# Shared keys and values with the tokens stationary and the weights split, the second layer's queries ahead of them, and a ring of 14 raw blocks

## The chip, the cores and the metric

The kernel runs on the 8 cores of one Trainium2 chip, all with the same program and the same weights; the cores differ in the tokens that they take. Each core has TensorE (PE, with its weight loads as PEld), VectorE (DVE), ScalarE (ACT), GpSimd (POOL) and SyncE (SP, which here only issues transfers), an on-chip memory of 128 partitions, and 8 accumulator banks of 128 x 512 float32 that PE writes. The metric is the device time of the slowest core in microseconds, lower is better.

## The reference

Two request groups (a prompt of 512 frames, and 64 frames of a running stream with 512 cached ones) go through one mLSTM layer with its feed-forward, then shared keys and values are made once, then one layer of stick-breaking attention with its feed-forward. What matters here:

```python
f, conv_rows = conv_ffn(x, g_ffn_norm[l], w_ffn_up[l], w_ffn_conv[l], b_ffn_conv[l], w_ffn_down[l], conv0[l])
x = x + f
if l == N_A_LAYERS - 1:
    kv = rmsnorm(x, g_kv_norm) @ w_kv            # keys: columns 0..1023, values: 1024..2047
    k_new, v_new = ...
# second layer
q = rmsnorm(x, g_mix_norm[l]) @ w_sb_q[j]
att = stick_breaking_attention(q, k_all, v_all)
x = x + att @ w_sb_o[j]
```

All of it is float32, with D = 1024, 8 heads of 128, and 128 token positions per core from the feed-forward on.

## The kernel before

**Stages.** A run of kind A is the mLSTM layer, its feed-forward (`ffn`) and the shared keys; a run of kind B is the queries, values, attention, output projection and second feed-forward. One A and one B make the short path (`FAST_RUNS` = 2), and only that runs here; six more runs stand behind a branch on `flag`.

**Weights.** All weights come as blocks of 128 x 1024 float32 (512 KB), in the order in which PE wants them. SP issues one transfer per block (`load_blocks`, L557) into a ring of `NRAW` = 13 slots, `wraw`. Before it issues block b it waits until slot b - 13 is free. There are 196 blocks in the two runs: 98 up to the end of the first feed-forward, then 8 of keys (`wka`), 8 of queries (`wqb`), 8 of values (`wva`), 8 of the output projection (`wob`) and 66 of the second feed-forward (44 `up`, 22 `down`).

**Two ways to multiply.** A *plain* block is used as float32 straight from `wraw`, and its slot is free once PE is done with it. A *split* block is first cut in two: ACT writes the rounded high half `whi` (L1076, type fp32r), DVE the rest `wlo` (L1370), in 4 slots (`NSP`). PE then takes three fp32r products in place of one float32 product: high x high, high x low, low x high. The raw slot is free as soon as `wlo` is written. Both engines split in the order of use (`split_until`), and each entry stands at a fixed place of that engine's program. In the kernel before, the mLSTM projections, all `up` blocks and half of the `down` blocks are split; `wka`, `wqb`, `wva`, `wob` and `wout` are plain.

**The stage between the feed-forwards.** When x is complete, ACT scales it by the gain of the keys' norm into `xn` (L1106). PE multiplies the keys with 128 x 128 pieces of the weights against `xn` as the 128 columns (L924 and L665: 32 products of 128 columns for 4 blocks), sums the squares (L639), and goes on with the other half of the keys. The result has the head dimension on the partitions, and DVE writes it times the inverse root into `kT` (L1672). Then come the queries in the same form from `xq` (L665, 64 products), the first half of the values with `xn` stationary and 512 columns of weights (`values`, L690, 8 products), the scores (L965), the second half of the values (L690), the sums (L981, L986) and the weighted values (L996). ACT and DVE turn scores into `sp` while PE makes the second half of the values.

**The last feed-forward.** Its group g has 4 `up` blocks into a bank U(g). ACT copies U(g) to `tok` (L1137), PE turns it (L717), DVE convolves, ACT applies gelu. In ACT's program some splits of later blocks stand ahead of the copy of U(g).

Of the kernel before, what the change touches and what calls it, by code (L numbers as in the profile page):

```python
# [5 lines left out]
P = 128  # L6
# [64 lines left out]
OFF_VA = OFF_KA + H  # L71
OFF_QB, OFF_VB, OFF_OB, OFF_FFNB = 0, 8, 16, 24
NB = OFF_FFNB + len(FFN_BLOCKS)
NRAW, NSP = 13, 4
# [19 lines left out]
def blocks_of(r):  # L94

    if RUNS[r][0] == "B":
        return NB
    return OFF_VA if paired(r) else OFF_VA + H

# [15 lines left out]
def plan():  # L115
# [4 lines left out]
    for r, (kind, ws) in enumerate(RUNS):  # L120
# [60 lines left out]
        if kind == "A":  # L181
# [36 lines left out]
            new("ka", 0, full=False), new("yT", 1), goes_on(3), filled("ka", 0), ends("ka", 0)  # L218
            new("ms", 2)
            four("ka", 1)  # L220
            new("rv")
            if not paired(r):
                values()
        else:
            tiles = key_tiles(ws)
            four("qb", 0), four("qb", 1)
# [29 lines left out]
def splits(kind, o):  # L256

    if kind == "A" and OFF_K <= o < OFF_OUT:
        return True
    at = o - (OFF_FFN if kind == "A" else OFF_FFNB)  # L260
    return 0 <= at < len(FFN_BLOCKS) and ffn_block_splits(FFN_BLOCKS[at])


def split_order():

    out = {}
    for r, (kind, _) in enumerate(RUNS):
        for o in range(FIRST[r + 1] - FIRST[r]):
            if splits(kind, o):
                out[FIRST[r] + o] = len(out)  # L270
    return out
# [6 lines left out]
class Norms:  # L278


    def __init__(self):
        self.norm, self.stat, self.squares = {}, {}, {}
        for r, (kind, _) in enumerate(RUNS):
            self.norm[r, 2 if kind == "A" else 0] = len(self.norm)
# [42 lines left out]
def build(nc, A, O):  # L327
    ctx = ExitStack()
    with ctx:
# [15 lines left out]
        x, xn = sb("x", [P, KT, W]), sb("xn", [P, KT, W])  # L345
# [80 lines left out]
        yst = sb("yst", [P, 8], scope=tail)  # L426
        tail.close()
# [22 lines left out]
        xn_ready = sem("xn_ready")  # L450
# [53 lines left out]
        def block_src(r, o):  # L504

            if RUNS[r][0] == "A":
# [12 lines left out]
                if o < OFF_VA:  # L519
                    return A["wka"][o - OFF_KA], D  # L520
                return A["wva"][o - OFF_VA], D
            if o < OFF_VB:
                return A["wqb"][o], D
            if not RUNS[r][1]:
                if o < OFF_OB:
                    return A["wva"][o - OFF_VB], D
            elif o < OFF_OB:
                return A["wva"][o - OFF_VB], D
# [81 lines left out]
        def _(pe):  # L610
# [69 lines left out]

            def values(r, b, parts=(0, 1)):

                for c in parts:
                    out = take(USE[r, "va", c])
                    for g in range(4):
                        at = b + 4 * c + g
                        ready(at)
                        for kk in range(2):
                            k = 2 * g + kk
                            ins = mm(out, xn[:, k, :], wraw[:, at % NRAW, kk * 512:(kk + 1) * 512], start=(k == 0),  # L690
                                     stop=(k == KT - 1))
                        ins.then_inc(out_full if g == 3 else w_used, 1)
# [79 lines left out]
            def run_a(r, ws):  # L772
# [65 lines left out]
                def own_tokens(b, u):  # L838

                    out = take(u)  # L840
                    for g in range(4):
                        ready(b + g)
                        for kk in range(2):
                            k = 2 * g + kk
                            hi, lo = halves(b + g, slice(kk * 512, (kk + 1) * 512))
                            mm(out, xhl[:, 3, k, 0, :], hi, start=(k == 0), stop=False)
                            mm(out, xhl[:, 3, k, 0, :], lo, start=False, stop=False)
                            ins = mm(out, xhl[:, 3, k, 1, :], hi, start=False, stop=(k == KT - 1))
                        ins.then_inc(out_full if g == 3 else w_used, 1)
# [65 lines left out]
                out = take(USE[r, "ka", 0])  # L915
                for half in range(2):
                    for j in range(4):
                        b = b0 + OFF_KA + j
                        if not half:
                            ready(b)  # L920
                        for k in range(4 * half, 4 * half + 4):
                            if j == 0:
                                pe.wait_ge(xn_ready, KT * NORMS.norm[r, 2] + k + 1)
                            ins = mm(out[:, j * W:(j + 1) * W], wraw[:, b % NRAW, k * P:(k + 1) * P], xn[:, k, :],  # L924
                                     start=(j == k == 0), stop=(j == 3 and k == KT - 1))
                        if half:
                            ins.then_inc(out_full if j == 3 else w_used, 1)
                        elif j == 0:
                            y_turned(r, 1)
                stats(r, 2, 0, KT)  # L930
                four_blocks(b0 + OFF_KA + 4, USE[r, "ka", 1], xn)
                roots_by_tokens(USE[r, "rv"], NORMS.stat[r, 2], 1)
                if not paired(r):
                    values(r, b0 + OFF_VA)

            def run_b(r, general):
                b0, n, tiles = FIRST[r], B_NO[r], key_tiles(general)
                nq = NORMS.norm[r, 0]
                kts = len(tiles)
                four_blocks(b0 + OFF_QB, USE[r, "qb", 0], xq, wait=lambda k: pe.wait_ge(xn_ready, KT * nq + k + 1))  # L940
                four_blocks(b0 + OFF_QB + 4, USE[r, "qb", 1], xq)
# [1114 lines left out]
```

## Time and profile before

| | us |
|---|---|
| three runs | 424.42, 425.67, 425.98 |
| median | 425.67 |
| the profiled execution, its own time | 428.33 |
| its span, slowest core (6) | 426.4 |
| spans of the eight cores | 421.0 to 426.4 |
| PE, DVE, ACT busy on core 6 | 408.6, 283.0, 245.6 |
| weight blocks moved, one core | 196 of 512 KB |

The profile is one execution, seen from its slowest core. The page gives busy times and the chain of work that ended last; the trace behind it gives each instruction's start and end, what ended each wait, the granted clock of PE as a share of 2.4 GHz, and what the 16 transfer engines moved in any stretch. A float32 product shows as two matmul records, so that 64 products are 128 records.

### The profile page before, as it was taken

The page shows a single profiled execution, that of the slowest core. Times are in us where ns is not written, and L with a number is a line of the kernel's source. Part 1 is how long each engine was busy: PE and PEld are TensorE (multiplying, and loading weights), DVE is VectorE, ACT ScalarE, POOL GpSimd, SP SyncE. Part 2 cuts the span into 40 slices and gives each one's busy share as a digit, 9 for nine tenths or more (in the row PEclk, how much of TensorE's full clock was granted, in tenths as well). Part 3 has the DMA queues.
Part 4 walks back from the last instruction along what each step waited for, and adds up shares of the span by engine and source line. Part 5 has one row for each costly group of instructions (what it writes and reads, how often), then busy time and mean ns, then how long its engine had stood idle before and what let it go on. Part 6 is the DMA issues. An engine that isn't in the chain of part 4 may idle for free.

```text
span 426.4 us, 5754 instructions; the slowest of 8 cores (421.0 to 426.4 us)
## 1 busy us (share of the span) xinstructions
PE 408.6 (96%) x2037; PEld 320.6 (75%) x2037; DVE 283.0 (66%) x521; ACT 245.6 (58%) x397; POOL 13.1 (3%) x32
## 2 busy tenths in 40 slices
PE   5999999999999989999999999999999999999973
PEld 5776878888899767777776799668987776777741
DVE  5765646249585899998997111045669989999742
ACT  3674446174846867777664540055576777677632
POOL 3200010000000000000001000000000000000000
PEclk9899999999999999999999999999999999999988
DMA  7999648455658999999999999997999899999911
GB/s 173 319 311 314 222 118 221 115 151 143 194 154 262 290 327 277 329 332 338 309 328 326 333 272 299 327 315 244 229 286 310 285 299 330 339 335 296 290 60 55
DMA packets 32484, 111.48 MB, mean 261 GB/s; under 512 B 3864, under 2 KB 5160, under 8 KB 32448
## 3 DMA queue, kind: packets, MB, share of 16 engines
q1 hardware_dynamic: 30848, 106.25, 80.4%
q0 software_dynamic: 1600, 4.79, 3.6%
q8 instruction: 18, 0.29, 0.3%
q14 instruction: 18, 0.15, 0.1%
HBM read 109.14 MB, written 1.89 MB: 260 GB/s over the span
## 4 chain that ended last, share of the span: by engine, by line
PE 85%; DMA 5%; DVE 4%; ACT 3%; issue 2%; SPq 0%; ACTq 0%; DVEq 0%
PE banks L665 12%; PE banks L728 8%; PE banks L707 7%; PE banks L709 7%; PE banks L708 7%; PE banks L787 5%; PE banks L789 5%; PE banks L788 5%; DMA wraw<-in_down 4%; PE banks L690 3%; PE banks L717 2%; PE banks L730 2%; PE banks L732 2%; PE banks L731 2%; ACT whi L1076 2%; PE banks L924 2%
## 5 line engine op out<-in xcount | busy, mean ns | idle before, releaser
L1370 DVE TENSOR_TENSOR wlo<-wraw,whi 128x1024 fp32r<-128x1024 f32 x133 | 158.9, 1221 | 37.8 <-ACT whi L1076 34.9
L1076 ACT ACTIVATE whi<-wraw 128x1024 fp32r<-128x1024 f32 x133 | 138.7, 1052 | 63.5 <-PE banks L709 38.2
L707 PE MATMUL banks<-whi,xf 128*128 128x512 f32 x176 | 77.1, 438 | 0.4 <-DVE wlo L1370 0.4
L709 PE MATMUL banks<-whi,xf 128*128 128x512 f32 x176 | 69.8, 396 | 0.0
L708 PE MATMUL banks<-wlo,xf 128*128 128x512 f32 x176 | 69.7, 396 | 0.0
L728 PE MATMUL banks<-wraw,hid 128*128 128x512 f32 x88 | 43.3, 611 | 0.0
L787 PE MATMUL banks<-whi,xhl 128*128 128x512 f32 x96 | 39.3, 409 | 3.2 <-DVE wlo L1382 3.2
L707 PEld LDWEIGHTS banks<-whi,xf 128*128 128x128 f32 x176 | 33.2, 189 | 11.9 <-issue 5.1
L708 PEld LDWEIGHTS banks<-wlo,xf 128*128 128x128 f32 x176 | 33.2, 189 | 10.7 <-issue 3.8
L709 PEld LDWEIGHTS banks<-whi,xf 128*128 128x128 f32 x176 | 33.1, 188 | 8.1
L788 PE MATMUL banks<-wlo,xhl 128*128 128x512 f32 x96 | 38.4, 400 | 0.0
L789 PE MATMUL banks<-whi,xhl 128*128 128x512 f32 x96 | 38.4, 400 | 0.0
L787 PEld LDWEIGHTS banks<-whi,xhl 128*128 128x128 f32 x96 | 18.4, 192 | 8.1 <-issue 3.6
L728 PEld LDWEIGHTS banks<-wraw,hid 128*128 128x128 f32 x88 | 15.8, 197 | 10.3 <-issue 9.6
L1127 ACT ACTIVATE gel<-acc,par 128x128 f32<-128x128 f32 x44 | 15.0, 388 | 12.8 <-DVE acc L1450 12.8
L788 PEld LDWEIGHTS banks<-wlo,xhl 128*128 128x128 f32 x96 | 18.4, 192 | 4.6 <-issue 0.2
L789 PEld LDWEIGHTS banks<-whi,xhl 128*128 128x128 f32 x96 | 18.3, 191 | 4.5
L730 PE MATMUL banks<-whi,hb 128*128 128x512 f32 x44 | 20.3, 460 | 1.2 <-DVE wlo L1370 0.7
L1137 ACT ACTIVATE tok<-banks,rstd 128x512 f32<-128x512 f32 x22 | 15.1, 685 | 5.6 <-PE banks L709 5.5
L732 PE MATMUL banks<-whi,hb 128*128 128x512 f32 x44 | 17.6, 399 | 0.0
L731 PE MATMUL banks<-wlo,hb 128*128 128x512 f32 x44 | 17.4, 394 | 0.0
L1290 ACT ACTIVATE za<-zc 128x256 f32<-128x256 f32 (+1 forms) x4 | 2.0, 516 | 26.4 <-DVE zc L1709 26.4
(236 smaller groups left out, 576.4 us busy)
## 6 DMA issues: line engine op xcount, KB each, us to landing
wraw<-in_up SPq DMA_DIRECT2D x88, 512.0 KB, 9.6
wraw<-in_down SPq DMA_DIRECT2D x44, 512.0 KB, 12.0
wraw<-in_wv SPq DMA_DIRECT2D x8, 512.0 KB, 21.7
wraw<-in_wo SPq DMA_DIRECT2D x8, 512.0 KB, 4.9
wraw<-in_wout SPq DMA_DIRECT2D x8, 512.0 KB, 4.0
wraw<-in_wka SPq DMA_DIRECT2D x8, 512.0 KB, 14.1
wraw<-in_wqb SPq DMA_DIRECT2D x8, 512.0 KB, 15.4
wraw<-in_wva SPq DMA_DIRECT2D x8, 512.0 KB, 15.5
```

Source lines behind the costliest of these rows:

```text
L665: ins = mm(out, wraw[:, b % NRAW, k * P:(k + 1) * P], src[:, k0 + k, :], start=(first and k == 0), stop=(last and k == n - 1))
L707: mm(out, xf[:, i, 0, :], hi, start=(i == 0), stop=False)
L708: mm(out, xf[:, i, 0, :], lo, start=False, stop=False)
L709: ins = mm(out, xf[:, i, 1, :], hi, start=False, stop=(i == KT - 1))
L728: return mm(y[c], hid[:, g % 3, 1, :], wraw[:, b % NRAW, cols], start=False, stop=(f == FT - 1))
L730: mm(y[c], hb[:, g % 3, 0, :], hi, start=first, stop=False)
L732: return mm(y[c], hb[:, g % 3, 1, :], hi, start=False, stop=False)
L787: mm(outs[t], xhl[:, t, k, 0, :], hi, start=(k == 0), stop=False)
L788: mm(outs[t], xhl[:, t, k, 0, :], lo, start=False, stop=False)
L789: ins = mm(outs[t], xhl[:, t, k, 1, :], hi, start=False, stop=(k == KT - 1))
L1076: a(whi[:, s % NSP, :], wraw[:, c % NRAW, :], ACT.Copy).then_inc(w_high, 1)
L1370: v.tensor_tensor(wlo[:, s % NSP, :], wraw[:, c % NRAW, :], fb(whi[:, s % NSP, :]), ALU.subtract).then_inc(w_split, 1)
```

## The change

- The second layer's queries are made first, in the place and form that the first half of the keys had (their scaled x goes to `xq` there), and their blocks come first in the ring.
- Keys and values are made with the tokens stationary (`by_tokens`): x is scaled and split into `xk` (8 copies on ACT, 8 subtractions on DVE), the 16 blocks of `wka` and `wva` are split, and PE takes three fp32r products of 512 columns per 128 rows of weights: 24 per 4 blocks.
- The keys then lie with tokens on the partitions, so ACT copies them to `tok` and PE turns them (8 transposes) before DVE writes `kT`.
- `NRAW` is 14, and the old tile `xn` is gone.
- In the paths behind the branch the same is done; GpSimd waits there for the values too.

```diff
-NRAW, NSP = 13, 4
+NRAW, NSP = 14, 4
...
+            def by_tokens(b, u, halves_of_x, wait=None):
+
+                out = take(u)
+                for g in range(4):
+                    ready(b + g)
+                    for kk in range(2):
+                        k = 2 * g + kk
+                        if wait is not None:
+                            wait(k)
+                        hi, lo = halves(b + g, slice(kk * 512, (kk + 1) * 512))
+                        mm(out, halves_of_x(k, 0), hi, start=(k == 0), stop=False)
+                        mm(out, halves_of_x(k, 0), lo, start=False, stop=False)
+                        ins = mm(out, halves_of_x(k, 1), hi, start=False, stop=(k == KT - 1))
+                    ins.then_inc(out_full if g == 3 else w_used, 1)
+
             def values(r, b, parts=(0, 1)):
 
                 for c in parts:
-                    out = take(USE[r, "va", c])
...
+                    by_tokens(b + 4 * c, USE[r, "va", c], lambda k, e: xk[:, k, e, :])
...
+                for c in range(2):
+                    by_tokens(b0 + ka_at(r) + 4 * c, USE[r, "ka", c], lambda k, e: xk[:, k, e, :],
+                              wait=None if c else (lambda k: pe.wait_ge(xk_ready, KT * n + k + 1)))
+                roots_by_tokens(USE[r, "rv"], NORMS.stat[r, 2], 1)
+                for c in range(2):
+                    copied(pe, USE[r, "ka", c])
+                    out = take(USE[r, "kT", c])
                     for j in range(4):
+                        ins = tr(out[:, j * W:(j + 1) * W], tok[:, c, j * P:(j + 1) * P], ident[:, :])
+                    ins.then_inc(out_full, 1)
...
+                for m in range(KT):
+                    a(xk[:, m, 0, :], x[:, m, :], ACT.Copy, scale=par[:, C_KV + m:C_KV + m + 1]).then_inc(xk_high, 1)
+                sk = SPLIT[b0 + ka_at(r)]
+                split_until(sk + 1)
                 inverse_root(USE[r, "ms", 2], W)
...
+                split_until(sk + H)
+                for c in range(2):
+                    u = USE[r, "ka", c]
+                    full(act, u)
+                    freed(a(tok[:, c, :], bank(u), ACT.Copy), u)
+                    split_until(sk + H + 3 + c)
...
+                for m in range(KT):
+                    dve.wait_ge(xk_high, KT * n + m + 1)
+                    v.scalar_tensor_tensor(out=xk[:, m, 1, :], in0=x[:, m, :], scalar=par[:, C_KV + m:C_KV + m + 1],
+                                           in1=fb(xk[:, m, 0, :]), op0=ALU.mult, op1=ALU.subtract).then_inc(xk_ready, 1)
+                sk = SPLIT[b0 + ka_at(r)]
+                split_until(sk + 1)
                 refine(stat[2], USE[r, "ms", 2], W)
...
             def run_b(r, general):
                 n, tiles = B_NO[r], key_tiles(general)
                 kts, zb = len(tiles), z_base(r)
+                split_until(SPLIT[FIRST[r] + OFF_VB] + H)
```

PE between the feed-forwards, before: the second half of the keys, the norm's root, the queries, the values around the scores.

```order
L665 MATMUL banks<-xn,wraw 128x128 x32
L656 MATMUL banks<-ident,rstd 128x8
L665 MATMUL banks<-xq,wraw 128x128 x64
L690 MATMUL banks<-wraw,xn 128x512 x8
L965 MATMUL banks<-qb,kc 128x64 x4
L965 MATMUL banks<-qb,kT 128x128 x4
L965 MATMUL banks<-qb,kc 128x64 x4
L965 MATMUL banks<-qb,kT 128x128 x4
L690 MATMUL banks<-wraw,xn 128x512 x8
```

The same place after the change (L700 to L702 is one trio out of 16 for the keys, then 8 for each half of the values).

```order
L674 MATMUL banks<-xq,wraw 128x128 x32
L700 MATMUL banks<-whi,xk 128x512
L701 MATMUL banks<-wlo,xk 128x512
L702 MATMUL banks<-whi,xk 128x512
...
L665 MATMUL banks<-ident,rstd 128x8
L950 MATMUL banks<-ident,tok 128x128 x8
L700 MATMUL banks<-whi,xk 128x512
...
L981 MATMUL banks<-qb,kc 128x64 x4
L981 MATMUL banks<-qb,kT 128x128 x4
```

The 64 products of the queries and 16 of the values give way to 96 products of 512 columns and 8 transposes; the scores stand where they stood, with half of the values on either side.

DVE in the same stretch, before: the inverse root, the keys, the queries, then the masked scores.

```order
L1405 TENSOR_TENSOR rstd<-nr,rstd_t 128x128
L1672 TENSOR_TENSOR kT<-banks,rstd 128x512 x2
L1675 COPY rv<-banks 128x1
L1691 SCALAR_TENSOR_TENSOR qb<-banks,rstd 128x512 x2
L1709 TENSOR_TENSOR zc<-banks,masks 128x256
```

And after, from the same root to the same masked scores.

```order
L1427 TENSOR_TENSOR rstd<-nr,rstd_t 128x128
L1701 SCALAR_TENSOR_TENSOR qb<-banks,rstd 128x512
L1392 TENSOR_TENSOR wlo<-wraw,whi 128x1024 x3
L1701 SCALAR_TENSOR_TENSOR qb<-banks,rstd 128x512
L1392 TENSOR_TENSOR wlo<-wraw,whi 128x1024 x7
L1712 COPY rv<-banks 128x1
L1716 TENSOR_TENSOR kT<-banks,rstd 128x512 x2
L1392 TENSOR_TENSOR wlo<-wraw,whi 128x1024 x5
L1748 TENSOR_TENSOR zc<-banks,masks 128x256
```

The last five splits of value blocks now stand ahead of the masked scores.

SP's loads and what each waits for, before: `wob` and the first of `up` wait for PE to be done with plain blocks.

```order
L557 DMA wraw<-in_wob 128x1024 [waits out_full]
L557 DMA wraw<-in_wob 128x1024 [waits w_used] x3
L557 DMA wraw<-in_up 128x1024 [waits out_full]
L557 DMA wraw<-in_up 128x1024 [waits w_used] x3
L557 DMA wraw<-in_up 128x1024 [waits out_full] x8
```

And after the change.

```order
L566 DMA wraw<-in_wva 128x1024 [waits out_full]
L566 DMA wraw<-in_wva 128x1024 [waits w_split] x2
L566 DMA wraw<-in_wob 128x1024 [waits w_split] x8
L566 DMA wraw<-in_up 128x1024 [waits w_split] x6
L566 DMA wraw<-in_up 128x1024 [waits out_full] x6
```

The fourteen loads of `wob` and the first `up` blocks in these rows now wait for DVE's splits of keys and values; the next six wait for PE's plain products, which from here on are those of the output projection.

## Rows read from the trace of the kernel before

**Rows 1.** Spans and mean granted clock of three cores.

```profile
core 2: 424.3 us, clock 0.986
core 3: 421.0 us, clock 0.992
...
core 6: 426.4 us, clock 0.988
```

**Rows 2.** The chain that ended last, core 6, 236:300: start, us, what.

```profile
248.57 7.15 PE banks L665 x64
...
255.87 14.49 PE banks L665 x128
270.36 6.87 PE banks L690 x16
277.23 3.57 PE banks L965 x32
280.80 6.87 PE banks L690 x16
```

**Rows 3.** The same chain, 365:392, in the last feed-forward.

```profile
379.00 0.44 PE banks L717 x4
...
386.09 0.23 PE banks L707
386.32 0.24 PE banks L708
...
388.20 0.44 PE banks L717 x4
```

**Rows 4.** The page's groups: line, engine, operation, shapes, count, busy, mean ns, idle before.

```profile
L1370 DVE TENSOR_TENSOR wlo<-wraw,whi 128x1024 fp32r<-128x1024 f32 x133 | 158.9, 1221 | 37.8 <-ACT whi L1076 34.9
L1076 ACT ACTIVATE whi<-wraw 128x1024 fp32r<-128x1024 f32 x133 | 138.7, 1052 | 63.5 <-PE banks L709 38.2
```

**Rows 5.** Stretches of core 6: PE, PEld, DVE, ACT, POOL busy; clock, DMA share, GB/s.

```profile
240.00:280.00 40.00, 40.00 (x312) 36.03 (x313) 5.85 (x13) 9.10 (x26) 0.55 (x1) 1.00 1.01 304
...
296.50:310.30 13.80, 13.80 (x126) 13.80 (x125) 8.59 (x18) 7.13 (x18) 0.00 (x0) 1.00 0.87 207
350.00:392.00 42.00, 42.00 (x175) 30.81 (x174) 37.81 (x73) 28.68 (x41) 0.00 (x0) 1.00 0.99 328
408.79:413.38 4.59, 4.59 (x11) 2.63 (x12) 3.78 (x11) 0.83 (x3) 0.54 (x1) 0.63 0.03 10
```

**Rows 6.** Loads issued in 240:280: KB each, median us from issue to landing.

```profile
wraw<-in_wva SPq DMA_DIRECT2D x8, 512.0 KB, 15.5
```

**Rows 7.** The same for loads issued in 296.5:310.3.

```profile
wraw<-in_up SPq DMA_DIRECT2D x7, 512.0 KB, 6.1
```

**Rows 8.** DVE's timeline around the scores: start, us, what, idle before it.

```profile
278.17 0.42 DVE L1709 TENSOR_TENSOR zc<-banks,masks 128x256 f32<-128x256 f32 x1 [7.08 <-PE banks L965]
...
284.62 1.21 DVE L1719 SCALAR_TENSOR_TENSOR za<-zc,za 128x256 f32<-128x256 f32 x2 [1.55 <-ACT za L1294]
```

**Rows 9.** ACT's timeline, core 6, at the end of the last feed-forward.

```profile
407.10 1.06 ACT L1076 ACTIVATE whi<-wraw 128x1024 fp32r<-128x1024 f32 x1 [1.87 <-DMA wraw<-in_down]
408.06 0.67 ACT L1137 ACTIVATE tok<-banks,rstd 128x512 f32<-128x512 f32 x1
```

**Rows 10.** PE's timeline at that place, core 6.

```profile
405.01 0.39 PE L730 MATMUL banks<-whi,hb 128*128 128x512 f32 x1
...
408.79 0.93 PE L717 MATMUL banks<-ident,tok 128*128 128x128 f32 x4 [2.21 <-ACT tok L1137]
...
412.14 0.94 PE L730 MATMUL banks<-whi,hb 128*128 128x512 f32 x1
```

**Rows 11.** The same three instructions of PE on core 3.

```profile
403.81 0.39 PE L730 MATMUL banks<-whi,hb 128*128 128x512 f32 x1
...
405.22 0.60 PE L717 MATMUL banks<-ident,tok 128*128 128x128 f32 x4
...
406.97 0.80 PE L730 MATMUL banks<-whi,hb 128*128 128x512 f32 x1
```

More of the change, by code:

```diff
@@ L217, in plan @@
             ffn(1)
[L218 to L221, printed above, removed]
+            if paired(r):
+                new("qb", 0, full=False), new("yT", 1), goes_on(3), filled("qb", 0), ends("qb", 0)
+                new("ms", 2)
+                four("qb", 1)
+            else:
+                new("yT", 1), new("ms", 2)
+            four("ka", 0), four("ka", 1)
+            new("rv"), new("kT", 0), new("kT", 1)
             if not paired(r):
@@ L253, with splits @@
 FIRST, USE, WHERE, RELEASE, FILL = plan()
[L256 to L260, printed above, removed]
+def splits(r, o):
+    if RUNS[r][0] == "A":
+        if OFF_K <= o < OFF_OUT or o >= ka_at(r):
+            return True
+        at = o - OFF_FFN
+    else:
+        if o < OFF_OB:
+            return True
+        at = o - OFF_FFNB
     return 0 <= at < len(FFN_BLOCKS) and ffn_block_splits(FFN_BLOCKS[at])
@@ L266, in split_order @@
     out = {}
-    for r, (kind, _) in enumerate(RUNS):
+    for r in range(len(RUNS)):
         for o in range(FIRST[r + 1] - FIRST[r]):
-            if splits(kind, o):
+            if splits(r, o):
                 out[FIRST[r] + o] = len(out)
@@ L281, in __init__ @@
     def __init__(self):
[L282 removed]
+        self.stat, self.squares = {}, {}
         for r, (kind, _) in enumerate(RUNS):
[L284 removed]
             for k in range(3 if kind == "A" else 1):
@@ L426, in build @@
         yst = sb("yst", [P, 8], scope=tail)
+        xk = sb("xk", [P, KT, 2, W], F32R, tail)
         tail.close()
@@ L838, in own_tokens @@
                 def own_tokens(b, u):
[L840 to L849, printed above, removed]
+                    by_tokens(b, u, lambda k, e: xhl[:, 3, k, e, :])
                 def queries_turned():
@@ L914, in run_a @@
                 ffn(r, b0 + OFF_FFN, 1, y)
-                out = take(USE[r, "ka", 0])
-                for half in range(2):
-                    for j in range(4):
[L918 to L929, printed above, removed]
@@ L930, in run_a @@
-                stats(r, 2, 0, KT)
-                four_blocks(b0 + OFF_KA + 4, USE[r, "ka", 1], xn)
-                roots_by_tokens(USE[r, "rv"], NORMS.stat[r, 2], 1)
+                if paired(r):
+                    out = take(USE[r, "qb", 0])
+                    for half in range(2):
+                        for j in range(4):
+                            b = b0 + OFF_KA + j
+                            if not half:
+                                ready(b)
+                            for k in range(4 * half, 4 * half + 4):
+                                if j == 0:
+                                    pe.wait_ge(xq_ready, KT * B_NO[r + 1] + k + 1)
+                                ins = mm(out[:, j * W:(j + 1) * W], wraw[:, b % NRAW, k * P:(k + 1) * P], xq[:, k, :],
+                                         start=(j == k == 0), stop=(j == 3 and k == KT - 1))
+                            if half:
+                                ins.then_inc(out_full if j == 3 else w_used, 1)
+                            elif j == 0:
+                                y_turned(r, 1)
+                    stats(r, 2, 0, KT)
+                    four_blocks(b0 + OFF_KA + 4, USE[r, "qb", 1], xq)
+                else:
+                    y_turned(r, 1)
+                    stats(r, 2, 0, KT)
@@ L1102, in inverse_root @@
                 a(nr[:, 0:width], nr[:, 0:width], ACT.Exp, scale=-0.5).then_inc(rstd_raw, 1)
-            def scaled(m, gain, dst):
-                a(dst[:, m, :], x[:, m, :], ACT.Copy, scale=par[:, gain + m:gain + m + 1]).then_inc(xn_ready, 1)
             def high_of_x(r, m, gain_):
@@ L1675, in run_a @@
                 freed(v.tensor_copy(rv[:, :], bank(u)[:, 0:1]), u)
+                for c in range(2):
+                    u = USE[r, "kT", c]
+                    full(dve, u)
+                    freed(v.tensor_tensor(kT[:, 4 * c:4 * c + 4, :], by_heads(bank(u)), spread_roots(4), ALU.mult), u)
+                if not paired(r):
+                    split_until(sk + 2 * H)
                 if not paired(r):
@@ L1687, in run_b @@
                 kts, zb = len(tiles), z_base(r)
-                for c in range(2):
-                    u = USE[r, "qb", c]
-                    full(dve, u)
-                    freed(v.scalar_tensor_tensor(out=qb[:, 4 * c:4 * c + 4, :], in0=by_heads(bank(u)), scalar=DH ** -0.5,
-                                                 in1=spread_roots(4), op0=ALU.mult, op1=ALU.mult), u)
+                split_until(SPLIT[FIRST[r] + OFF_VB] + H)
                 def slot(g, k):
@@ L1849, in run_b @@
                     pool.wait_ge(spilled, 32 * EARLIER)
+                    for c in range(2):
+                        copied(pool, USE[r, "va", c])
                     for w in range(EARLIER):
```

74 lines of the change are left out of this document (33 added, 41 removed).

## The prediction

> **What bounds the kernel now.** I read the spans of the cores first, then the chain that ended last, then the stretches with their transfer rates, then both engines' timelines at the end. PE is busy 408.6 of 426.4 us, so in most places the end moves only if PE has less to do. In the stage between the feed-forwards the chain is PE alone: second half of the keys 7.15 us, queries 14.49, values 6.87, scores 3.57, values 6.87, piece behind piece [rows 2]. DVE is busy 5.85 us of 40 there and ACT 9.10 [rows 5]. A second bound stands right behind it: transfers. In 240:280 the transfer share is 1.01 and a block takes 15.5 us from issue to landing [rows 5, 6], in 350:392 it is 0.99 at 328 GB/s [rows 5]. A block of 524,288 bytes at 328 GB/s is 1.60 us, while PE's group of six blocks in the feed-forward takes 388.20 - 379.00 = 9.20 us, 1.53 a block [rows 3]. So in the feed-forward PE eats blocks slightly faster than they come, and lives on the lead of the ring. In 296.5:310.3, the output projection, it is the other way round: the rate is 207 GB/s and a load lands after 6.1 us [rows 5, 7], because each waits for a slot. Transfer time is wasted there.
>
> That lead runs out once, at the very end. On core 6 ACT waits 1.87 us for a `down` block, splits it at 407.10, and only then copies the last U (408.06), for which PE has waited 2.21 us [rows 9, 10]. Core 3 shows the same place without the wait. Against core 3, core 6 is 405.01 - 403.81 = 1.20 us late before it, 408.79 - 405.22 = 3.57 late at the transposes, 412.14 - 406.97 = 5.17 late behind them [rows 10, 11]. The wait cost 2.4 us, and 1.6 more went since PE, fast until then, ran at a granted share of 0.63 (between 1.2 and 2.4 GHz) in 408.79:413.38 [rows 5]. 4.0 us in all, on this core.
>
> **The change, part by part.**
> *Queries first.* They take over, instruction for instruction, the place and form of the keys (7.15 us for the second half, [rows 2]); their scaled x replaces `xn` one for one. Cost 0. What leaves is the old block of queries: minus 14.49 us.
>
> *Keys.* 48 fp32r products of 512 columns. Such products start 0.23 and 0.24 us apart in the feed-forward [rows 3]; I take 0.235, so 11.28 us. Behind them 8 transposes, 2 x 0.44 = 0.88 [rows 3], and a hand-over: the second four wait for ACT's copy of the second half, 0.67 us [rows 9]. The norm's small product and the first four transposes (0.44) lie under it. Not less than 0; not more than the copy plus one split queued ahead of it, 0.67 + 1.05 [rows 4, 9]. I take 0.4, near the copy less its cover. Keys together: plus 12.56.
>
> *Values.* Each half is 24 x 0.235 = 5.64 in place of 6.87 [rows 2, 3]: minus 1.23, twice, minus 2.46.
>
> *PE's sum:* -14.49 + 12.56 - 2.46 = -4.4 us; bounds -4.8 and -3.1 from the hand-over.
>
> *Splitting.* 16 blocks x 1.22 = 19.5 us more for DVE, x 1.05 = 16.8 for ACT [rows 4], and 16 small scalings between them. PE takes 6 x 0.235 = 1.41 us a block, so DVE keeps pace with 0.19 to spare, and both were nearly idle there [rows 5]. I cost it at nothing; the cover is that the first four blocks are split under the queries' second half. DVE's entries for queries and keys stand between these splits; if they made it late, PE would wait for a split, and what is late next is the keys' first or last block.
>
> *Splits ahead of the masked scores.* DVE now splits the last value block before it masks. That block's split slot is free when the first half of the values ends, so ACT 1.05 and DVE 1.22 put the mask 2.4 us behind the scores' first product, where it now is 278.17 - 277.23 = 0.94 behind [rows 2, 8]. Of this 1.5 us I carry 0.8 into the softplus chain, since the later tiles wait for PE's scores anyway. The last `sp` is ready at 285.83 now, 8.6 us behind the first score [rows 2, 8]; it would be 9.4. PE is through scores and values at 3.57 + 5.64 = 9.2, and needs the last `sp` only for the second half of the sums, about 1.3 later. So 0, bound 1.5 if the masks' whole delay came through.
>
> *Transfers.* The ring of 14 adds one block of lead, 1.6 us. And as keys and values are split, 14 loads wait for splits, not for PE, so the loads that stood idle in 296.5:310.3 are issued earlier: (1 - 207/328) x 13.8 = 5.1 us of transfer time come back [rows 5]. Together blocks can land 6.7 us earlier at the end, against PE 4.4 us earlier. The wait of 2.4 is then just covered: 6.7 - 4.4 = 2.3. So the tail should lose most of its 4.0 us on core 6. How much of that the slowest core shows is smaller. Core 2 ends at 424.3 [rows 1] with its own later start and next to no wait, and sets the end once core 6 is cured. And the median of the runs, 425.67, is 2.7 below the profiled execution's 428.33, which is 1.9 over its span; that hints at a smaller wait in a usual run. Bounds 0 and 4.0; I take 1.1, about half of the 2.1 between cores 6 and 2.
>
> The HBM Reference of the Trainium skill (Specifications) gives about 358 GB/s per core with both of a pair streaming, at which a block would take an estimated 1.46 us and the feed-forward would not outrun its loads; the trace's 328 GB/s decides here [rows 5].
>
> *Sum:* 428.33 - 4.4 - 1.1 = 422.8 for an execution like the profiled one, and 425.67 - 4.4 - 1.1 = **420.2** for the median.
>
> **The rivals.**
> *Everything comes through.* The slowest core of a usual run does have core 6's wait in full, and it goes: -4.4 - 4.0, 417.3. For it: the wait is caused by loads, and 6.7 us of load time come free. Against it: cores 2 and 3.
>
> *Hand-overs and splits take their share.* DVE has only 0.19 us a block to spare, its order mixes splits with queries and keys, the loads that feed it land with no surplus (15.5 us from issue, [rows 6]). The hand-over at its bound 1.7 in place of 0.4, and 1.5 at the masks, with no gain at the tail: -4.4 + 1.3 + 1.5 = -1.6, and part of the tail's 1.1: 423.0.
>
> *Loads set the end, and PE's gain is handed back.* Keys and values now want a block per 1.41 us where 304 GB/s gives one per 1.72 [rows 5]: 16 blocks fall 5 us further behind. If the eight cores, all loading without a pause, are each slower, the 5.1 us do not come back and only the ring's block remains: -1.6, 424.0. For it: share 1.01 in 240:280. Against: 6.1 us landings in the projection.
>
> *Slower than before.* One mechanism: the last value block lands late, DVE stands at its split with the masks queued behind it, ACT's softplus waits for the masks, and PE waits for `sp` before the sums, then runs at the lower clock. PE has 1.3 us of room. From there each microsecond of lateness costs one, and the clock adds what it did at 408.79, 1.6. It beats the gain of 5.5 once the block is 1.3 + 5.5 - 1.6 = 5.2 us late; at 8 us late it is 8 - 1.3 + 1.6 - 5.5 = 2.8 over: 428.5. The loads' 15.5 us show that a queue exists, but the block is issued early enough that I see no 5 us.
>
> That PE's clock falls after idle stretches between bursts is a rule of TensorE: Matmul & The Clock Gate in the Trainium skill (Why this matters for your kernels); by that rule, with which the 0.63 of [rows 5] agrees, every wait in the new stage would be dearer than its length.
>
> **How the numbers follow.** Forecast 420.2 (418.7 to 421.7): 0.50. Everything through, 417.3: 0.17. Hand-overs and splits, 423.0: 0.15. Loads, 424.0: 0.12. Slower, 428.5: 0.06. A difference below 0.5% (2.13 us, so 423.54 to 427.80) can't be told from none. The first two and most of the third are faster: 0.82 of chance with a little of the loads' case; within 0.5%: 0.13; slower: 0.05. The range 417.0 to 423.8 leaves out the slower case, about half or more of the loads' case, and a little below.
>
> **What would show it.** PE from the end of the queries to the end of the second values should take 11.3 + 1.3 + 5.6 + 3.6 + 5.6 = 27.4 us against 14.49 + 6.87 + 3.57 + 6.87 = 31.8. One gap of 0.2 to 0.6 us should stand at the second four transposes, none at the sums. Loads of the projection and of the first `up` blocks should be issued several us earlier against PE, at over 300 GB/s through the projection. At the end ACT should find its last `down` blocks landed, and PE's clock should stay at 1.00. Wrong would be: PE idle ahead of the keys' products or the sums, products over 0.24 us apart, a landing that still ends ACT's wait at the last U, or loads no faster in the projection than 207 GB/s.

## The result, and the profile after

| | before | after |
|---|---|---|
| median, us | 425.66 (4 runs) | 419.80 (4 runs, 419.17 to 420.13) |
| the profiled execution | 428.33 | 419.86 |
| spans of the eight cores | 421.0 to 426.4 | 415.6 to 418.1 |
| PE, DVE, ACT busy, slowest core | 408.6, 283.0, 245.6 | 402.5, 304.4, 263.1 |

The ratio is 0.9861, 95% interval 0.984 to 0.9881: 5.9 us, against 5.5 forecast. Here and below executions are left out in which the cores of one die ran at a lower granted clock than the others.

The spans of three cores, the slowest of them core 4:

```profile
core 0: 415.6 us, clock 0.994
...
core 4: 418.1 us, clock 0.987
...
core 7: 416.0 us, clock 0.997
```

The chain that ended last, core 4, with the columns of [rows 2]; the queries, the keys, the scores and the sums stand in it:

```profile
248.88 7.15 PE banks L674 x64
256.03 0.23 PE banks L700
...
267.19 0.15 PE banks L665
267.34 1.19 PE banks L950 x8
...
274.11 3.57 PE banks L981 x32
...
283.26 0.43 PE banks L997 x2
...
286.83 3.75 PE banks L1012 x32
```

From the end of the 7.15 us to the sums it is 283.26 - 256.03 = 27.23 us. The same stretch before held 0.15 of the norm's product ahead of the queries (255.87 less the end of the 7.15 at 255.72) and ran to 280.80 + 6.87 = 287.67 [rows 2], so 31.95. PE saved 4.7 us. The keys' 48 products took 267.19 - 256.03 = 11.16, that is 0.2325 each; the small product and the eight transposes 0.15 + 1.19 = 1.34; each half of the values 283.26 - (274.11 + 3.57) = 5.58.

What DVE and ACT split, as in [rows 4], each 16 more at the same mean:

```profile
L1392 DVE TENSOR_TENSOR wlo<-wraw,whi 128x1024 fp32r<-128x1024 f32 x149 | 178.3, 1221 | 40.5 <-ACT whi L1092 37.4
L1092 ACT ACTIVATE whi<-wraw 128x1024 fp32r<-128x1024 f32 x149 | 155.5, 1052 | 67.0 <-PE banks L725 38.3
```

DVE's timeline around the scores, to be laid beside [rows 8]: the last split, the masks, the last `sp`:

```profile
275.30 1.22 DVE L1392 TENSOR_TENSOR wlo<-wraw,whi 128x1024 fp32r<-128x1024 f32 x1 [0.17 <-ACT whi L1092]
276.44 2.66 DVE L1748 TENSOR_TENSOR zc<-banks,masks 128x256 f32<-128x256 f32 x4
...
282.58 1.21 DVE L1758 SCALAR_TENSOR_TENSOR za<-zc,za 128x256 f32<-128x256 f32 x2 [1.56 <-ACT za L1316]
```

The first score's product starts at 273.95 in PE's timeline. The masks start 276.44 - 273.95 = 2.5 us behind it, and the last `sp` is ready at 283.79, 9.8 behind it. Counted from the chain's 274.11, as the prediction counts, that is 2.3 and 9.7. PE has no idle time ahead of the sums.

Stretches of core 4, columns as in [rows 5]: the stage in two parts, the output projection, the last feed-forward, its end.

```profile
240.00:274.00 34.00, 33.92 (x224) 30.17 (x223) 23.73 (x33) 24.84 (x42) 0.55 (x1) 1.00 1.00 319
274.00:292.00 18.00, 17.86 (x115) 15.32 (x114) 11.12 (x22) 11.90 (x22) 0.53 (x1) 1.00 0.97 315
292.00:306.00 14.00, 14.00 (x128) 14.00 (x127) 8.59 (x18) 7.21 (x18) 0.00 (x0) 1.00 0.76 230
346.00:388.00 42.00, 42.00 (x175) 30.82 (x174) 37.80 (x72) 28.79 (x41) 0.00 (x0) 1.00 1.01 332
400.00:410.50 10.50, 10.50 (x38) 6.34 (x36) 5.47 (x15) 4.39 (x9) 0.54 (x1) 1.00 0.02 7
```

DVE is busy 23.73 of 34 us where it was 5.85 of 40, and PE still has 33.92 of 34. The projection moves 230 GB/s at a share of 0.76: the ring limits the loads there as it did before. At the end PE is busy 10.50 of 10.50 us at a clock of 1.00, where core 6 had 2.21 us of wait and 0.63 [rows 5, 10].

The loads that were issued in 255:277, columns as in [rows 6]; they find a full queue:

```profile
wraw<-in_wob SPq DMA_DIRECT2D x8, 512.0 KB, 13.5
wraw<-in_up SPq DMA_DIRECT2D x6, 512.0 KB, 16.3
```

And those issued in the projection, 292:306:

```profile
wraw<-in_up SPq DMA_DIRECT2D x6, 512.0 KB, 4.7
```

The end of the last feed-forward on ACT, beside [rows 9]:

```profile
399.46 1.07 ACT L1092 ACTIVATE whi<-wraw 128x1024 fp32r<-128x1024 f32 x1 [0.21 <-PE banks L725]
400.87 0.69 ACT L1149 ACTIVATE tok<-banks,rstd 128x512 f32<-128x512 f32 x1 [0.34 <-PE banks L725]
```

And on PE, beside [rows 10, 11]:

```profile
401.78 0.40 PE L748 MATMUL banks<-whi,hb 128*128 128x512 f32 x1
402.02 0.60 PE L733 MATMUL banks<-ident,tok 128*128 128x128 f32 x4
```

On this core ACT's last split ahead of the last U waits for PE, no longer for a transfer, and the last transposes follow their forerunner without a gap. PE has none there on any of the eight cores. From the start of the output projection to the end of the span the cores take 127.3 to 127.7 us (mean 127.4); before, they took 127.4 to 131.6 (mean 128.9), core 6 the longest, in an execution that was 2.7 us over the median. The `down` block that ACT splits ahead of the last U is the one to watch. Call the time from its landing to the start of its split the reserve. Before, the reserve was 0.02 us on every core (ACT stood waiting for it); after, it is 0.02 on core 6 and 0.5 to 1.6 on the others. Two blocks earlier the reserve went from 0.02 to 4.4 us to 4.9 to 6.9.

### The profile page after: what moved, and what is told of

Read it like the earlier page. It is cut to its first block, busy times and chain, and to the rows that moved or that the text cites. A ratio compares the mean times of both kernels' runs of the same rounds, so it can differ in the third digit from the quotient of the medians.

```text
span 418.1 us, 5705 instructions; the slowest of 8 cores (415.6 to 418.1 us)
## 1 busy us (share of the span) xinstructions
PE 402.5 (96%) x1981; PEld 318.6 (76%) x1981; DVE 304.4 (73%) x545; ACT 263.1 (63%) x415; POOL 13.1 (3%) x32
## 4 chain that ended last, share of the span: by engine, by line
PE 89%; DVE 4%; ACT 3%; DMA 1%; issue 1%; SPq 0%; ACTq 0%; DVEq 0%
PE banks L674 9%; PE banks L723 9%; PE banks L744 8%; PE banks L725 8%; PE banks L724 8%; PE banks L803 6%; PE banks L804 6%; PE banks L805 6%; PE banks L702 3%; PE banks L700 3%; PE banks L701 3%; PE banks L746 2%; PE banks L748 2%; PE banks L747 2%; PE banks L733 2%; ACT whi L1092 2%
## 5 line engine op out<-in xcount | busy, mean ns | idle before, releaser
L1392 DVE TENSOR_TENSOR wlo<-wraw,whi 128x1024 fp32r<-128x1024 f32 x149 | 178.3, 1221 | 40.5 <-ACT whi L1092 37.4
L1092 ACT ACTIVATE whi<-wraw 128x1024 fp32r<-128x1024 f32 x149 | 155.5, 1052 | 67.0 <-PE banks L725 38.3
L803 PE MATMUL banks<-whi,xhl 128*128 128x512 f32 x96 | 39.9, 415 | 3.1 <-DVE wlo L1404 3.1
L744 PE MATMUL banks<-wraw,hid 128*128 128x512 f32 x88 | 41.9, 593 | 0.0
L805 PE MATMUL banks<-whi,xhl 128*128 128x512 f32 x96 | 38.9, 405 | 0.0
L1122 ACT ACTIVATE xf<-x,par 128x128 fp32r<-128x128 f32 x16 | 6.4, 402 | 16.1 <-DVE x L1415 16.1
```

What stands on the lines that cost most here:

```text
L744: return mm(y[c], hid[:, g % 3, 1, :], wraw[:, b % NRAW, cols], start=False, stop=(f == FT - 1))
L803: mm(outs[t], xhl[:, t, k, 0, :], hi, start=(k == 0), stop=False)
L805: ins = mm(outs[t], xhl[:, t, k, 1, :], hi, start=False, stop=(k == KT - 1))
L1092: a(whi[:, s % NSP, :], wraw[:, c % NRAW, :], ACT.Copy).then_inc(w_high, 1)
L1392: v.tensor_tensor(wlo[:, s % NSP, :], wraw[:, c % NRAW, :], fb(whi[:, s % NSP, :]), ALU.subtract).then_inc(w_split, 1)
```

## The experiments

Each run stands beside the kernel before on the same chip, in three batches on two chips; the medians of the kernel before were 425.84, 425.98 and 425.58.

**The changed kernel again.** It is the basis for the others.

> The changed kernel once more, beside the three kernels that follow, for a pair of times from one chip. Expected 419.8 us (419.2 to 420.2), 5.9 us under the kernel before.

Measured 419.96 us (419.35 to 420.21), ratio 0.9846 (0.9817 to 0.9875).

**The ring at 13 and at 12**, the rest of the change kept.

```diff
-NRAW, NSP = 14, 4
+NRAW, NSP = 13, 4
```

> The changed kernel with a ring of 13 in place of 14. Every load may be issued one block later and, while transfers are saturated, lands 1.6 us later (524,288 bytes at about 330 GB/s). Theory (the fourteenth block only buys lead at the end): on the changed kernel ACT starts the last split but one 0.0 to 1.6 us after its block landed, and PE has about 1.4 us of other products between the last U and its transposes, so nearly all of the 1.6 us is hidden: 419.8 to 420.6 us. Rival (the fourteenth block carries the tail's part of the gain): the wait at the last U comes back as it was before, with its lower clock, 421.3 us or more.

> The changed kernel with a ring of 12. Two blocks of lead less than in the changed kernel, 3.2 us. Theory: the last blocks now land about 3.2 us later, 1.5 to 2 us after PE wants the turned U; PE waits that long and loses up to 1.6 us more to the lower clock: 421.5 to 423.5 us, with a wait of PE at the last transposes of 1 to 2.5 us in the trace. Rival (the lead in the last feed-forward is set by how early the shared stage's splits free their slots and not by the ring's size): within 0.5 us of the changed kernel.

With 13 slots 420.69 us, ratio 0.988 (0.9848 to 0.9912); with 12 slots 423.08, ratio 0.993 (0.9901 to 0.9959). Against 14 slots that is 0.7 us and 3.1. The 0.7 alone is within the scatter (420.00 to 422.48 with 13 slots), the 3.1 is not, and the traces show both. With 13, PE waits 0.7 to 1.6 us at the last transposes on four cores and 0.2 on two more; with 12, 0.4 to 3.8 us on all eight. From the start of the output projection to the end of the span the eight cores take 127.4 us in the mean with 14 slots, 128.3 with 13 and 130.3 with 12. The slowest core with 12 slots, ACT:

```profile
403.29 1.06 ACT L1092 ACTIVATE whi<-wraw 128x1024 fp32r<-128x1024 f32 x1 [1.44 <-DMA wraw<-in_down]
404.25 0.67 ACT L1149 ACTIVATE tok<-banks,rstd 128x512 f32<-128x512 f32 x1
```

PE on that core:

```profile
404.97 0.65 PE L733 MATMUL banks<-ident,tok 128*128 128x128 f32 x4 [3.75 <-ACT tok L1149]
```

And the stretch behind it:

```profile
404.00:410.00 6.00, 5.03 (x14) 2.77 (x14) 4.07 (x12) 2.42 (x7) 0.54 (x1) 0.72 0.02 8
```

This is the picture of [rows 9, 10] with its lower clock, so the wait depends on the ring, and PE's faster stage alone does not make it worse than it was: the changed kernel with the old ring of 13 waits at most 1.6 us where core 6 had waited 2.21. The medians agree: with 13 slots in both, the changed kernel is 425.84 - 420.69 = 5.2 us faster, PE's 4.7 and 0.5 more.

**The ring of 14 in the kernel before**, alone. The old tile `xn` moves to memory that is free in this path.

```diff
-NRAW, NSP = 13, 4
+NRAW, NSP = 14, 4
```

> The kernel before with a ring of 14 alone (its scaled x lies in another place, else nothing is changed). Theory: one block more of lead, 1.6 us, in the saturated last feed-forward; the last but two of the down blocks lands 1.6 us earlier, which takes most of the wait at the last U with its lower clock: 424.0 to 424.8 us, 0.9 to 1.6 under the kernel before. Rival (the transfers' rate and not the ring sets those landings, or a usual run has hardly any wait there): 425.3 to 425.9 us.

Measured 425.17 us beside 425.98, ratio 0.9976 (0.9961 to 0.9991), 0.8 us. PE waits at the last transposes on none of the eight cores, and from the projection on they take 127.4 to 127.7 us, as in the changed kernel. So the ring, not the stage, cures the tail; and what the cure is worth in the median is a fifth of the 4.0 us that core 6 showed.

**Who frees the fourteen slots.** SP waits for PE's use of the 16 shared blocks, not for their splits, with all else as changed.

```diff
-                    if b - NRAW in SPLIT:
+                    if b - NRAW in SPLIT and not (r < FAST_RUNS and SHARED <= b - NRAW < SHARED + 2 * H):
```

> The changed kernel, but the raw slots of the 16 blocks of keys and values are only taken as free when PE has used the block, not when it is split. It tells apart where the loads' lead at the end comes from. By the prediction's step (14 loads that waited for PE now wait for splits, which gives back 5.1 us of transfer time) the last blocks land up to 5 us later and the wait at the last U comes back: 422 to 424 us. Rival, from the trace after: the loads issued in 255:277 land only 13 to 17 us later, so transfers were saturated then and an issue 2.5 blocks later changes no landing; 419.6 to 420.2 us.

Measured 420.16 us (419.67 to 420.20), ratio 0.9847 (0.9818 to 0.9876): no difference. The loads issued in 255:277, as above for the changed kernel:

```profile
wraw<-in_wob SPq DMA_DIRECT2D x8, 512.0 KB, 9.4
...
wraw<-in_up SPq DMA_DIRECT2D x2, 512.0 KB, 10.9
```

They are issued up to 7 us later and land after 9.4 and 10.9 us in place of 13.5 and 16.3; on core 4 each lands within 1.1 us of its time in the changed kernel. The first load behind the shared slots, block 136, lands at 297.21 on core 4, and at 297.02 in the changed kernel. An earlier issue into a full queue gives nothing. This refutes the 5.1 us of the prediction.

**Values left plain**, keys split, ring 13: the values' part taken back alone, to be read against the changed kernel with 13 slots.

```diff
-                    by_tokens(b + 4 * c, USE[r, "va", c], lambda k, e: xk[:, k, e, :])
+                    out = take(USE[r, "va", c])
+                    for g in range(4):
...
+                            ins = mm(out, xn[:, k, :], wraw[:, at % NRAW, kk * 512:(kk + 1) * 512], start=(k == 0),
+                                     stop=(k == KT - 1))
```

> The changed kernel with the values as plain float32 products again, from their own scaled x (8 more small copies on ACT), and a ring of 13; keys and queries as changed. It prices the values' part: each half takes 6.87 us in place of 5.60, so plus 2.5 us on PE: 422.3 us if nothing else moves (421.9 to 422.7). Rival (the tail's gain hangs on the ring and on splitting the values too): the tail's 1.5 comes back as well, 423.5 us or more.

Measured 424.61 us (422.77 to 427.23), ratio 0.9972 (0.9947 to 0.9998), 3.9 over the changed kernel with 13 slots by the two ratios, which come from different chips. The chain's stage is 2.6 longer (two times 6.87 for 5.58). The remaining 1.3 us are less than the two intervals leave open. At the end four cores wait 0.4 to 2.4 us for the last U. The slowest of them, ACT:

```profile
404.57 1.06 ACT L1100 ACTIVATE whi<-wraw 128x1024 fp32r<-128x1024 f32 x1 [1.34 <-DMA wraw<-in_down]
```

and PE:

```profile
406.25 0.66 PE L741 MATMUL banks<-ident,tok 128*128 128x128 f32 x4 [2.43 <-ACT tok L1157]
```

But with 13 slots the changed kernel waits there too. From the projection on the eight cores take 128.2 us in the mean here and 128.3 there, and only the longest is longer, 130.2 for 129.1. The single executions spread over 4.5 us, so this run does not settle where the 1.3 come from.

**The wait taken out by order, not by the ring.** In the kernel before, ACT copies the last U ahead of the splits that had stood in front of it (both feed-forwards have this code).

```diff
-                    split_until(min(ahead + NSP + 3, end))
+                    if g != FG - 1:
+                        split_until(min(ahead + NSP + 3, end))
```

> The kernel before, where for the last group alone ACT copies the last U ahead of the two splits that stood before it. It takes the transfer's wait out of the way of the copy and changes nothing else. If the wait at the last U was the whole of the tail's part, the time falls by what the tail gave in the changed kernel, about 1.5 us: 424.0 to 424.6 us, and the trace shows PE's transposes of the last U without the 2.2 us of idle time. If the late block is needed soon after in any case, PE waits for its split in place of the copy, and less than 0.5 us is gained.

Measured 427.47 us, ratio 1.0034 (1.0019 to 1.0049): 1.5 us slower, a miss. ACT at the end, core 5:

```profile
406.26 0.69 ACT L1138 ACTIVATE tok<-banks,rstd 128x512 f32<-128x512 f32 x1 [2.57 <-PE banks L709]
406.85 1.99 ACT L1076 ACTIVATE whi<-wraw 128x1024 fp32r<-128x1024 f32 x2
408.75 0.29 ACT L1145 ACTIVATE hb<-hid 128x128 fp32r<-128x128 f32 x1
```

What PE waited for on this core, over the whole span (us, times, longest):

```profile
PE banks L730 <- DVE hb L1469: 2.6, 2, 1.8
```

The copy is early now, but the two splits stand in front of `hb` instead, and PE waits for that: 1.8 us in the first feed-forward, 0.9 in the last. Before, this wait was 0.5 in the first and nothing in the last, so 1.3 us of the added waiting stand in the first. From the projection on every core now takes 128.5 to 129.1 us, 128.8 in the mean; the kernel before took 128.9 in its profiled execution, which was a long one. So the last feed-forward shows no gain either. The order moved the wait to another operand; the ring took it away.

**The masks made later.** A spare tile is written 4 times, then 16 times, by DVE ahead of the masked scores.

```diff
+                if not general:
+                    for _ in range(16):
+                        own.link(v.memset(rstd_t[:, :], 0.0))
```

> The changed kernel with 4 writes of 128x512 zeros into a scratch tile on DVE, each waited for, ahead of the masked scores. It measures the room that the prediction's slower case rested on. Lateness is read from the trace (first masked score against the first score's product). Theory: PE needs the last softplus only for the second half of the sums, 1.0 us behind where it is ready now, so of a lateness d PE loses d - 1.0: for d of 1.6 to 2.4 us, 0.6 to 1.4 us, 420.4 to 421.2 us. Rival (the chain behind the sums has no room, each microsecond counts from the first): 421.4 to 422.2 us.

> The changed kernel with 16 writes of a spare tile on DVE ahead of the masked scores, the later form of the run with 4 of them. Four made the masks 2.6 us later and cost 2.0 us, 1.6 of it in waits of PE at the sums and the weighted values. 16 make them about 4 x 2.6 = 10.5 us later. The prediction's slower case (1.3 us of room, then one for one, and 1.6 us for the lower clock behind the wait) gives 420.0 + 10.5 - 1.3 + 1.6 = 430.8, with a granted clock well under 1.00 behind the sums. The rival is the same without the clock: 10.5 less the 0.6 that the run with 4 left uncharged, so 429.9 with the clock near 1.00. It tests as well where the loads get their pace: if the ring is the limit in the output projection, blocks of the last feed-forward land later by what PE lost, and ACT's reserve at the last down blocks stays as it was; if the loads had their own pace there, blocks land as in the unchanged kernel and the reserve grows by about 9 us, to 10 or more.

With 4: 421.99 us, ratio 0.9904 (0.9877 to 0.9931), 2.0 over the changed kernel, though on another chip. The traces say the same: from the first score to the output projection every core takes 18.5 us in place of 16.5. On core 1 the masks start 5.1 us behind the first score at 273.72, 2.6 later than unchanged:

```profile
278.84 2.67 DVE L1752 TENSOR_TENSOR zc<-banks,masks 128x256 f32<-128x256 f32 x4
```

PE's waits in 270:300 there:

```profile
PE banks L997 <- DVE za L1762: 1.2, 2, 0.8
PE banks L1012 <- DVE zc L1775: 0.3, 1, 0.3
```

PE's timeline there, the two halves of the sums and the weighted values:

```profile
283.50 0.70 PE L997 MATMUL banks<-za,neg_tri 128*128 128x256 f32 x2 [0.45 <-DVE za L1762]
...
286.26 0.70 PE L997 MATMUL banks<-za,neg_tri 128*128 128x256 f32 x2 [0.77 <-DVE za L1762]
...
288.59 0.46 PE L1012 MATMUL banks<-zc,vv 128*128 128x128 f32 x2 [0.34 <-DVE zc L1775]
```

The 2.6 us of lateness cost 2.0, so there were only 0.6 us to spare. The granted clock stays at 1.00. From the first sum to the weighted values it is 288.59 - 283.50 = 5.1 us in place of 3.7, since DVE hands over the two halves of `sp` 2.8 us apart and PE now stands waiting for the second. With 16: 432.98 us, ratio 1.0176 (1.016 to 1.0192), 13.0 over. On core 7 the masks start at 286.80, 10.5 us later than unchanged. PE's wait, and the stretch around it:

```profile
PE banks L997 <- DVE za L1762: 8.4, 1, 8.4
```

```profile
283.00:300.00 17.00, 8.52 (x30) 5.84 (x29) 11.51 (x25) 8.98 (x19) 0.53 (x1) 0.70 0.53 180
```

The same stretch on core 4:

```profile
283.00:300.00 17.00, 8.86 (x45) 6.80 (x46) 11.25 (x26) 9.46 (x19) 0.53 (x1) 0.80 0.46 161
```

On core 7, from the first sum to the weighted values, it is 297.95 - 291.44 = 6.5 us in place of 286.83 - 283.10 = 3.7: 2.8 us more, behind a wait of 8.4, at a granted clock of 0.70 over the stretch. Half of the 2.8 is not the clock's: the run with 4 writes took 5.1 us here at a clock of 1.00. The other 1.4 us go with the clock, which stood at 0.50 from 287.2 to 297.4 on this core, and another 0.2 go with it in the weighted values. On core 4, behind the same wait, it was back at 1.00 from 294.0, and the low clock cost 0.2 us in all. From the first score to the projection the cores take 26.6 to 28.1 us in place of 16.5. The spans of the slowest cores differ by 429.2 - 418.1 = 11.1 us. The time outside the span is 3.4 to 3.7 us in the four runs of this kernel where it is 1.7 for the changed one; that gives the rest of the 13.0, and why it grew is open.

This run also shows where the loads take their pace. Landing of two blocks, and the reserve, on core 4:

| | block 136, landed | reserve | block 190, landed | reserve | first split of the last feed-forward |
|---|---|---|---|---|---|
| before | 305.60 | 10.9 | 397.02 | 5.1 | 296.62 |
| before, ring 14 | 300.42 | 14.9 | 394.73 | 6.2 | 295.38 |
| changed, ring 13 | 297.87 | 12.4 | 389.49 | 6.5 | 290.39 |
| changed | 297.02 | 14.0 | 388.89 | 7.8 | 291.12 |
| changed, SP waits for PE | 297.21 | 14.3 | 389.46 | 7.7 | 291.62 |
| changed, masks 10.5 us late | 305.89 | 14.7 | 399.32 | 6.8 | 300.63 |

Blocks are counted from 0 in the order of the loads. Block 136 is the seventh `up` block, and its slot is one that a plain block of the projection frees; block 190 is the sixth from the end. With the masks late the stage is 9.5 us longer on this core, and the blocks come 8.9 and 10.4 later. The reserve stays within 1 us of the changed kernel's. Loads with their own pace would have gained 9 us of reserve.

One core is a thin base for the smaller differences: the reserve of block 190 differs by 3.5 us between the cores of one execution (3.3 to 6.8 before). In the mean of the eight cores it is 4.9 us before and 5.2 in the changed kernel with 13 slots, and 4.0 with 12. With 14 it is 7.2 and 7.4 in two executions of the old stage, 7.0 to 7.8 in three of the changed one, 6.9 where SP waits for PE and 7.5 with the masks 10.5 us late. So the ring sets the reserve, and the stage leaves it where it is.

**The pair.** The changed kernel and the kernel before with 14 slots, on the same chip, to see whether anything is left beside ring and stage.

> The changed kernel once more, beside the kernel before with a ring of 14 on the same chip. If the change is the ring (0.9 us there) and PE's 4.4 us and nothing else, this is 4.3 to 4.5 us below that one. From runs on two chips the difference was 425.17 - 419.96 = 5.2, so the rival is that another 0.8 us comes from elsewhere, and the pair shows it again. Expected 419.9, ratio 0.986.

> The kernel before with a ring of 14, beside the changed kernel on the same chip. Expected 425.1 (425.17 on another chip). The difference to the changed kernel is 4.3 to 4.5 us if only PE's work differs, 5.2 if something else is gained.

Measured 419.94 and 425.00 us (ratios 0.9865, 0.985 to 0.9881, and 0.9984, 0.9974 to 0.9994), a difference of 5.06. From the end of the keys' or queries' second half to the weighted values the chains differ by 4.7 us. Another 0.2 lies outside the span (1.7 us against 1.9). The last 0.2 is within the scatter. No third gain is needed. Of the 4.7 the values' 2.6 were also taken back in a run; the keys' and queries' 2.1 (14.49 and 0.15 before, 11.16 and 1.34 after) are read from the chains alone.

## Why the prediction was right, point by point

*PE's sum* was given as -4.4 us (bounds -4.8 and -3.1) and measured as -4.7. Each product was a little cheaper than 0.235 (0.2325, over 96 products 0.24 us), and the hand-over cost 1.19 - 0.88 = 0.3 in place of 0.4. The stage came out at 27.2 us for 27.4. Right.

*Queries first at no cost*: their second half is 7.15 us in both chains. Right.

*Splits at no cost*: 16 more each at 1221 and 1052 ns, PE busy 33.92 of 34 us. DVE's 0.19 us a block were enough. Right.

*Masks behind the last split*: 2.3 us behind the first score of the chain for 2.4 forecast, the last `sp` 9.7 behind for 9.4. Right in sign and in that it cost nothing. But *PE's room of 1.3 us* was too large: the run with 4 writes leaves 0.6. The step counted only the sums' second half, which has about 1.0; the weighted values wait for DVE's `zc` of these sums as well, and with 4 writes 0.3 us of wait stands there. The slower rival was thus nearer than its price said. Its other two prices held: behind the room each microsecond cost one, 9.9 us for 10.5 of lateness (8.5 up to the sums, and the 1.4 in them that are there at full clock), and the low clock added 0.2 to 1.7 us by core where it had 1.6. What it lacked for the 13.0 us was the smaller room and the 1.7 to 2.0 us that came outside the span. The granted clock fell to 0.50 within the wait of 8.4 us and stood there behind it. Such a drop behind idle stretches is what TensorE: Matmul & The Clock Gate of the Trainium skill (Why this matters for your kernels) warns of, and this trace agrees. That every wait in the new stage would be dearer than its length, as the prediction put it, did not hold: with 4 writes PE waited 0.5, 0.8 and 0.3 us and its clock stayed at 1.00.

*Transfers, the step that failed*: "14 loads wait for splits, not for PE, so the loads that stood idle in 296.5:310.3 are issued earlier: (1 - 207/328) x 13.8 = 5.1 us of transfer time come back." The loads were issued earlier, as said, and it was worth nothing. The projection still moved 230 GB/s, not over 300, and a change of who frees these slots moved no landing on core 4 by more than 1.1 us and left the time. The prediction had read the reason itself and left it out of this step: in 240:280 the queue was full at a share of 1.01 [rows 5], so earlier issues could only wait longer. In its place the runs show this. In the projection the loads wait for PE's plain blocks, so from there on each block lands as much earlier or later as PE is. PE's 4.7 us pass into the loads in full and need no repayment. The step had set a gain of loads against PE's gain as two independent amounts; they are one. What counts for the reserve is the ring's fourteenth slot: with it the reserve of block 190 grew from 4.9 us to 7.2 and 7.4 in the old stage and from 5.2 to 7.0 to 7.8 in the changed one, where the step had 1.6 us for it. The forecast "the tail should lose most of its 4.0 us" came true for that reason alone. The step's net lead, 6.7 - 4.4 = 2.3 us, lies near the measured 2.1 to 2.9 (4.9 to 7.0 to 7.8) by luck: 5.1 us that did not come less 4.4 us that had not to be repaid.

*The tail* was taken at 1.1 us, with bounds 0 and 4.0. Measured are 5.9 - 4.7 = 1.2, of which the ring has 0.7 with the changed stage (0.6 to 0.8 with the old one) and 0.2 lie outside the span; the last 0.3 is within the scatter. The 1.1 was no sum but half of a difference between two cores, taken for want of better, so its nearness is luck as well. The reasoning by core 2, that the slowest core would be one with a late start and no wait, was right. In the changed kernel's profile core 4 is the slowest: PE waits there 3.1 us for the first split weights of a mLSTM projection where core 3 waits 1.9, and nowhere at the end.

*The other rivals.* "Everything comes through" (417.3) fell because the slowest core of a usual run had not lost core 6's 4.0 us: the ring alone takes the wait away on all cores and is worth 0.8 us in the median. "Hand-overs and splits take their share" (423.0) fell with 0.3 us at the transposes and no wait at the masks. "Loads set the end" (424.0) fell although its premise held: the projection's time did not come back, and 16 blocks came at 319 GB/s where PE wanted them faster. They had been loaded ahead under the queries, and afterwards the pace was PE's again.

The last feed-forward moved 332 GB/s at a share of 1.01, and with 12 slots it ran out of reserve on all eight cores. By the HBM Reference of the Trainium skill (Specifications), about 358 GB/s a core, an estimated 1.46 us a block for PE's 1.53, it would have needed no reserve. The measurement decides.

## What to carry to other kernels

Ask of every load what it waits for in the last stretch in which transfers are idle: if that is PE's use of a slot, all later loads move with PE, and the size of the ring sets how long the reserve lasts. Releasing slots earlier while the queue was full gained nothing here. And where the vector engines stand idle beside it, a float32 product of 512 columns can give way to three split ones: 0.70 us for 0.86 here, at no cost as long as each split (1.22 us) fits under six of them (1.40 us).

## What was not expected of the hardware

After one and the same wait of 8.4 us PE's granted clock came back at different times on different cores: it stood at 0.50 until 297.4 on core 7 and until 294.0 on core 4, where PE had started again at 291.4 and 291.0. So the low clock cost 1.7 us on the one and 0.2 on the other. And the time outside the span, 1.7 to 2.0 us in every other kernel here, was 3.4 to 3.7 in that one.
